# Loads in order of first use with all norm scales in one array, and scores of two heads as two row tiles

## The diff under test

At the start: the eleven scale vectors and the convolution weights, until now 15 loads, are laid into one array on the host and loaded by one DMA. The key half of `w_xkv` is loaded in two parts, each with its own semaphore, between the two tiles of `mem`. The first two tiles of `x` are loaded ahead of all of `w_in`; both wait for the memory transposes.

In phase B: `qz` and the step `stage` that fills it are gone. The scores of the two heads of a pair are products over 64 rows, taken straight from `qT` and `kT`: the even head on rows 0 to 63, the odd one on rows 64 to 127, interleaved. Score PSUM grows to hold two heads (five banks in `att`, was four), and `X` shrinks from two banks to one; so the second half of the output projection waits until the first is read out, and `turn_h` becomes two steps. There are four buffers of probabilities (were two). `ORDER` has four score steps for a tile, not eight.

```diff
         for b in range(2):
             sp.dma_start(m.xin[b][:], d.mem[b * P:(b + 1) * P, :]).then_inc(mem_in[b], 16)
-        (15 loads of scales and convolution weights; w_xkv in two halves)
+            if b == 0:
+                sp.dma_start(m.gains[:], d.gains).then_inc(gains, 16)
+            memory_weights(b)
+        memory_weights(2)
+        sp.wait_ge(m_tr, MT)
+        sp.wait_ge(m_sq, MT)
+        for b in range(2):
+            sp.dma_start(m.xin[b][:], rows(d.x, b)).then_inc(x_in[b], 16)
         for i, (a, b) in enumerate(IN_PARTS):
             sp.dma_start(m.w_in[:, :, a:b], d.w_in[:, a:b].rearrange("(k p) n -> p k n", p=P)).then_inc(win_in[i], 16)
-            if i == 0:
-
-                sp.wait_ge(m_tr, MT)
-                sp.wait_ge(m_sq, MT)
-                for b in range(2):
-                    sp.dma_start(m.xin[b][:], rows(d.x, b)).then_inc(x_in[b], 16)
...
-ORDER = [("stage", 0, 0), ("norm_q", 0, 2), ("choose", 0, 3), ("values", 6, 1),
-         ("scores", 0, 0), ("project_b", 0, 1), ("turn_q", 0, 2), ("rank", 0, 3), ("turn_p", 7, 1), ("scores", 1, 0),
-         ("values", 7, 1), ("scores_x", 0, 2), ("norm_a", 0, 1), ("turn_p", 0, 0), ("project_b", 1, 1),
-         ("scale_a", 0, 1), ("weigh_x", 0, 2), ("values", 0, 0), ("turn_a", 0, 1), ("scores", 2, 0), ("turn_x", 0, 2),
-         ("stage", 1, 0),
-         ("project_a", 0, 1), ("turn_p", 1, 0), ("values_x", 0, 2), ("values", 1, 0), ("scores", 3, 0),
-         ("project_a", 1, 1), ("convolved", 0, 0), ("turn_p", 2, 0), ("project_x", 0, 2), ("values", 2, 0),
-         ("scores", 4, 0), ("turn_h", 0, 1), ("turn_p", 3, 0), ("project_x", 1, 2), ("square_r", 0, 2),
-         ("values", 3, 0), ("scores", 5, 0),
-         ("query", 0, 1), ("turn_p", 4, 0), ("turn_r", 0, 2), ("values", 4, 0), ("scores", 6, 0),
-         ("query", 1, 1), ("mean_q", 0, 1), ("turn_p", 5, 0), ("route", 0, 2), ("values", 5, 0), ("turn_p", 6, 0),
-         ("scores", 7, 0), ("scale_r", 0, 2)]
+ORDER = [("norm_q", 0, 2), ("choose", 0, 3), ("values", 6, 1),
+         ("scores", 0, 0), ("turn_q", 0, 2), ("rank", 0, 3), ("turn_p", 7, 1), ("values", 7, 1),
+         ("project_b", 0, 1), ("scores_x", 0, 2), ("norm_a", 0, 1), ("turn_p", 0, 0),
+         ("scale_a", 0, 1), ("weigh_x", 0, 2), ("values", 0, 0), ("turn_a", 0, 1), ("scores", 1, 0), ("turn_x", 0, 2),
+         ("project_a", 0, 1), ("turn_p", 1, 0), ("values_x", 0, 2), ("values", 1, 0),
+         ("project_b", 1, 1), ("project_a", 1, 1), ("convolved", 0, 0), ("turn_p", 2, 0), ("project_x", 0, 2),
+         ("values", 2, 0), ("scores", 2, 0), ("turn_h", 0, 1), ("turn_p", 3, 0), ("project_x", 1, 2), ("turn_h", 1, 1),
+         ("square_r", 0, 2), ("values", 3, 0),
+         ("query", 0, 1), ("turn_p", 4, 0), ("turn_r", 0, 2), ("values", 4, 0), ("scores", 3, 0),
+         ("query", 1, 1), ("mean_q", 0, 1), ("turn_p", 5, 0), ("route", 0, 2), ("values", 5, 0), ("turn_p", 6, 0),
+         ("scale_r", 0, 2)]
...
+            def some(head, at, to):
+                own, first = slice(head * HEAD, (head + 1) * HEAD), key - head * WINDOW
+                return nc.tensor.matmul(att[:, at:to], m.qT[own, pair, rows(tile)], m.kT[own, pair, first + at:first + to],
                                         start=True, stop=True)
+
+            some(0, *even[0])
+            if even[1:]:
+                some(1, *odd[0]).then_inc(odd_mm, 1)
+                some(1, *odd[1])
+                pe.wait_ge(odd_mm, (tile.t - BAND_TILES + 1) * PAIRS + pair + 1)
+                some(0, *even[1]).then_inc(sc_mm, 2)
+            else:
+                for at, to in odd:
+                    last = some(1, at, to)
+                last.then_inc(sc_mm, 2)
...
         def project_b(c, tile):
-            after(pe, qxT_a if c else qxn_v, tile)
+            if c:
+                pe.wait_ge(x2_v, part(tile, 0))
+            else:
+                after(pe, qxT_a, tile)
```

More of the change, by code:

```diff
@@ L58 @@
 SLOT_BYTES = KD * SLOT_COLS * 4
+GAINS = 4 * KD + 2 * CS + 4 + CONV_W * CS
 def expert_weights(eng, m, d, i, e):
@@ L141, in lay_out @@
     m.before = s.put("before", [P, P])
[L142 to L152, removed]
+    m.gains = s.put("gains", [P, GAINS])
+    sizes = (KD, KD, KD, KD, CS, CS, 1, 1, 1, 1, CONV_W * CS)
+    (m.g_mix, m.g_x, m.g_ffn, m.g_mem, m.g_a, m.g_b, m.g_xq, m.g_xk, m.g_q, m.g_k, m.conv_w) = (
+        m.gains[:, sum(sizes[:i]):sum(sizes[:i + 1])] for i in range(len(sizes)))
+    m.conv_w = m.conv_w.rearrange("p (j c) -> p j c", j=CONV_W)
     m.seen = s.put("seen", [P, E])
@@ L227, in lay_out @@
     return m
-N_GAINS = 7 + 4 + CONV_W
 IN_PARTS = ((3 * D_ATT, N_IN), (0, 2 * D_ATT), (2 * D_ATT, 3 * D_ATT))
@@ L243, in phase_a @@
     consts = sem("a_consts")
-    gains, g_mem_in = sem("a_gains"), sem("a_g_mem_in")
-    wxkv_in = [sem(f"a_wxkv_in{i}") for i in range(2)]
+    gains = sem("a_gains")
+    wxkv_in = [sem(f"a_wxkv_in{i}") for i in range(3)]
     win_in = [sem(f"a_win_in{i}") for i in range(3)]
@@ L273, in _, with memory_weights @@
     def _(sp):
+        keys, values = slice(0, D_X), slice(D_X, 2 * D_X)
+        parts = [(k, keys) for k in (slice(0, KD // 2), slice(KD // 2, KD))] + [(slice(0, KD), values)]
+        w_xkv = d.w_xkv.rearrange("(k p) n -> p k n", p=P)
+        def memory_weights(i):
+            k, at = parts[i]
+            sp.dma_start(m.w_xkv[:, k, at], w_xkv[:, k, at]).then_inc(wxkv_in[i], 16)
         for b in range(2):
             sp.dma_start(m.xin[b][:], d.mem[b * P:(b + 1) * P, :]).then_inc(mem_in[b], 16)
-        with nc.allow_non_contiguous_dma(reason="a gain to a partition"):
-            sp.dma_start(m.g_mem[:], d.norm_mem_g.rearrange("(k p) -> p k", p=P)).then_inc(g_mem_in, 16)
@@ L354, in mem_product @@
             for k in range(KD):
+                if half == 0 and b == 0 and k % 4 == 0:
+                    pe.wait_ge(wxkv_in[k // 4], 16)
                 last = nc.tensor.matmul(kvp[b][half], xm[b][:, k, :], m.w_xkv[:, k, half * D_X:(half + 1) * D_X],
@@ L367, in _ @@
         for half in range(2):
-            pe.wait_ge(wxkv_in[half], 16)
+            if half:
+                pe.wait_ge(wxkv_in[2], 16)
             for b in range(MT):
@@ L452, in copy_out @@
             act.wait_ge(tr, t1)
-            act.wait_ge(g_mem_in, 16)
+            act.wait_ge(gains, 16)
             for k in range(KD // 2, KD):
@@ L476, in _ @@
             nc.scalar.activation(m.vx[:, b, :], kvp[b][1], ACT.Copy, scale=m.ssm[:, b:b + 1]).then_inc(m_v, 1)
-        act.wait_ge(gains, 16 * N_GAINS)
+        act.wait_ge(gains, 16)
         for b in range(MT):
@@ L549, in copy_out @@
             last.then_inc(done, 1)
-        dve.wait_ge(g_mem_in, 16)
+        dve.wait_ge(gains, 16)
         for b in range(MT):
@@ L575, in _ @@
         norm(0, 1, x_sq, x_ms)
-        dve.wait_ge(gains, 16 * N_GAINS)
+        dve.wait_ge(gains, 16)
         nc.vector.tensor_scalar(m.g_q[:], m.g_q[:], HEAD ** -0.5, None, ALU.mult)
@@ L682, in phase_b @@
     px = s.put("px", [P, XH, MEM])
+    w_r = s.put("w_r", [P, KD, E])
+    b_r = s.put("b_r", [P, E])
     sqq = yaT[:].rearrange("p k t -> p (k t)")
@@ L686, in phase_b @@
     s.at = m.own
-    qz = s.put("qz", [P, HEADS, P])
     ybs = s.put("ybs", [P, CS, P])
-    p = [s.put(f"p{b}", [P, WINDOW]) for b in range(2)]
+    p = [s.put(f"p{b}", [P, WINDOW]) for b in range(4)]
     pt = s.put("pt", [P, WINDOW])
@@ L696, in phase_b @@
     pxT = s.put("pxT", [P, 2 * XH, P])
-    w_r = s.put("w_r", [P, KD, E])
-    b_r = s.put("b_r", [P, E])
     neg_half = s.put("neg_half", [P, XH])
@@ L718, in phase_b @@
     assert s.at <= nc.sbuf_usable_end, s.at
-    att = psum("b_att", [P, 2048])
-    ps, ptp, po = att[:, 0:WINDOW], att[:, 1024:1024 + WINDOW], att[:, 1024 + WINDOW:1024 + WINDOW + P]
-    X = psum("b_x", [P, 1024])
+    att = psum("b_att", [P, 2560])
+    ps = [att[:, odd * WINDOW:(odd + 1) * WINDOW] for odd in range(2)]
+    ptp, po = att[:, 1536:1536 + WINDOW], att[:, 1536 + WINDOW:1536 + WINDOW + P]
+    X = psum("b_x", [P, 512])
     Y = psum("b_y", [P, 1024])
@@ L732, in phase_b @@
         sem(x) for x in ("sc_mm", "sc_v", "ex_a", "at_mm", "pt_a", "av_mm", "o_v"))
-    qz_v = sem("qz_v")
+    odd_mm = sem("odd_mm")
     yb_p, x_in, x2_in = sem("yb_p"), sem("bx_in"), sem("x2_in")
@@ L804, in load_x @@
                 sp.wait_ge(x2_in, tile.m * 16)
-                sp.wait_ge(th_mm, tile.m)
+                sp.wait_ge(th_mm, 2 * tile.m)
                 sp.wait_ge(sq2_a, tile.m)
@@ L809, in load_x @@
                 sp.wait_ge(sc_mm, HEADS * TILES)
-                sp.wait_ge(qz_v, 2 * TILES)
                 sp.wait_ge(yb_p, TILES)
@@ L859, in _ @@
         nc.clear_and_free_semaphores(m.done_sems)
-        nc.gpsimd.memset(qz[:], 0.0).then_inc(zeroed, 1)
         nc.gpsimd.memset(neg_half[:], -0.5).then_inc(consts, 1)
@@ L867, in _ @@
         nc.gpsimd.memset(xb[:], 0.0).then_inc(zeroed, 1)
-        pool.wait_ge(zeroed, 2)
+        pool.wait_ge(zeroed, 1)
```

(81 more changed lines are left out.)

## The computation

```python
h = rmsnorm(x, norm_mix_g)
q, k, v, bg, cg, xv = split(h @ w_in)            # q, k, v: 8 heads x 64
s = q_norm(q) @ k_norm(k).T * 64**-0.5 + rel_bias  # own chunk of 64 and 8 chunks before
y_a = softmax(s) @ v
y_b = bg * conv3(cg * xv)
x = x + concat(rmsnorm(y_a), rmsnorm(y_b)) @ w_out
x = x + cross_attention(rmsnorm(x), rmsnorm(mem))  # 4 heads x 128, 256 memory tokens, w_xkv, w_xq, w_xo
x = x + moe(rmsnorm(x))                            # 32 experts, top 4, clamped SwiGLU
```

## Baseline

| | before |
|---|---|
| median of 3 runs | 2513.02 us (2511.11 to 2515.59) |
| profiled execution, its own time | 2511.19 us |
| its span in the profile | 2509.6 us |
| TensorE busy | 2386.8 us (95%) |
| VectorE busy | 926.2 us (37%) |
| ScalarE busy | 588.7 us (23%) |
| TensorE busy in 0 to 20 / 20 to 40 / 40 to 60 us | 10.16 / 20.00 / 13.75 us |
| TensorE busy in 480 to 850 us | 349.77 of 370 us |
| TensorE busy in 850 to 1000 us | 126.80 of 150 us |

### Profiler output for the unedited kernel

The page is one execution under the profiler, slowest core; times in us unless marked ns, Lnnn a source line. Parts: engine busy times, 40 slices in busy tenths (PEclk is TensorE's granted clock), DMA queues, the critical chain, the costliest instruction groups (busy, mean ns, idle before and its releaser), DMA issues.

```text
span 2509.6 us, 59838 instructions
## 1 busy us (share of the span) xinstructions
PE 2386.8 (95%) x24540; PEld 2050.3 (82%) x24541; DVE 926.2 (37%) x2551; ACT 588.7 (23%) x1425; POOL 268.6 (11%) x328
## 2 busy tenths in 40 slices
PE   7999998899999879999999999999999999999997
PEld 4768775455555549999999999999999999999996
DVE  1323232344444334455445443443343332222221
ACT  2112111233443312332232222212211121111111
POOL 0000001011111120111111111110111000001100
PEclk9999999999999989999999999999999999999998
DMA  8500003200011637999999988888887776766530
GB/s 314 63 14 17 0 1 148 90 34 35 35 41 37 193 109 276 367 371 369 370 379 353 342 293 299 298 295 283 275 273 266 254 255 223 228 224 225 195 123 16
DMA packets 240034, 500.68 MB, mean 200 GB/s; under 512 B 16760, under 2 KB 19344, under 8 KB 239904
## 3 DMA queue, kind: packets, MB, share of 16 engines
q1 hardware_dynamic: 223568, 452.90, 50.2%
q0 software_dynamic: 16336, 45.83, 8.8%
HBM read 461.07 MB, written 33.42 MB: 197 GB/s over the span
## 4 chain that ended last, share of the span: by engine, by line
PE 75%; issue 2%; DVE 2%; ACT 1%; DMA 1%; POOL 0%; DVEq 0%; ACTq 0%; SPq 0%; POOLq 0%
PE c_gu L1568 38%; PE c_gu L1588 19%; PE b_x L988 2%; PE b_x L1003 2%; PE b_att L944 2%; PE c_y L1534 2%; PE c_tr L1527 2%; PE b_y L1045 2%; PE b_x L981 1%; PE b_att L961 1%; DMA w_out_sb<-in_w_out 1%; PE b_att L952 1%; PE b_y L1019 1%; PE b_y L1037 1%; ACT px L1144 0%
## 5 line engine op out<-in xcount | busy, mean ns | idle before, releaser
L1568 PE MATMUL c_gu<-xT,w 128*64 128x96 f32 (+12 forms) x12544 | 965.9, 273 | 33.6 <-issue 31.9
L1568 PEld LDWEIGHTS c_gu<-xT,w 128*64 128x64 f32 (+1 forms) x12544 | 952.8, 157 | 43.1 <-issue 42.3
L1588 PE MATMUL c_gu<-aT,w 128*64 128x96 f32 (+12 forms) x6272 | 486.7, 272 | 1.4 <-issue 1.3
L1588 PEld LDWEIGHTS c_gu<-aT,w 128*64 128x64 f32 (+1 forms) x6272 | 470.5, 153 | 9.3 <-issue 7.6
L1705 ACT ACTIVATE sg<-g 128x256 f32<-128x256 f32 x256 | 106.8, 417 | 866.7 <-DVE g L1747 866.7
L1732 DVE TENSOR_SCALAR y<-c_y,cur 128x512 f32<-128x512 f32 x128 | 93.0, 747 | 543.0 <-PE c_y L1534 541.5
L1747 DVE TENSOR_SCALAR g<-c_gu,bg 128x256 f32<-128x256 f32 x256 | 123.5, 483 | 360.9 <-PE c_gu L1568 357.5
L1710 ACT ACTIVATE yT<-c_gu,bd 128x256 f32<-128x256 f32 x256 | 121.4, 474 | 329.3 <-PE c_gu L1588 329.3
L388 PE MATMUL a_cv<-hT,w_in_sb 128*128 128x128 f32 x1536 | 175.9, 277 | 1.3 <-DVE hT L547 1.3
L388 PEld LDWEIGHTS a_cv<-hT,w_in_sb 128*128 128x128 f32 x1536 | 174.6, 194 | 1.7 <-DVE hT L547 1.7
L124 POOL DMA_INDIRECT xg<-h_rows,idx x66 | 63.9, 968 | 797.1 <-PE c_tr L1527 429.5
(11 more groups left out here) (274 smaller groups left out, 1773.0 us busy)
## 6 DMA issues: line engine op xcount, KB each, us to landing
w<-in_w_gate_up SPq DMA_DIRECT2D x128, 2048.0 KB, 10.2
w<-in_w_down SPq DMA_DIRECT2D x64, 2048.0 KB
xin<-in_x SPq DMA_DIRECT2D x16, 512.0 KB, 3.7
w_in_sb<-in_w_in SPq DMA_DIRECT2D x1, 6144.0 KB, 18.2
w_xkv_sb<-in_w_xkv SPq DMA_DIRECT2D x2, 2048.0 KB, 13.8
w_in_sb<-in_w_in SPq DMA_DIRECT2D x1, 4096.0 KB, 30.2
w_out_sb<-in_w_out SPq DMA_DIRECT2D x1, 4096.0 KB, 25.6
xin<-xin SPq DMA_DIRECT2D x8, 512.0 KB, 2.9
```

The source lines that it names most:

```text
L1568: last = nc.tensor.matmul(gup[at:at + m_, j % 4, half * UNIT:half * UNIT + n], w[i][:, k, c + 2 * at + half:c + 2 * (at + m_):2], xT[:, k, ...
L1588: last = nc.tensor.matmul(gup[at:at + m_, i % 4, 0:n], w[s_][:, k, c + at:c + at + m_], aT[:, k, 0:n], start=(k == 0), stop=(k == FS - 1))
```

## On the chip

The kernel now needs 2.2% more time.

The changed kernel took 2568.58 us (median of 4 runs, 2566.78 to 2569.78) where the kernel before took 2512.07 us, now also the median of 4: a ratio of 1.0224, 95% interval 1.0206 to 1.0242, so 2.2% slower. The profiled execution took 2569.2 us, its span is 2567.6 us against 2509.6.

What follows compares the result with a forecast made beforehand. TensorE was taken to bound the kernel almost everywhere. From 2513 us, 5.5 at the start and about 4 in phase B (about 28 saved, 20 plus about 4 given back) came off, phase C nothing: about 2504 us, range 2489 to 2517.

Steps and rivals of the forecast that it cites:

- Start: Kernel start: key weights in two parts and x in front shorten TensorE's waits for loads; gain about 5.5 us.
- Scores: Phase B scores: two row halves run at once, saving 3 to 4 us a full-band tile; with the query wait about 28.
- the wait for the padded query: Phase B, TensorE's wait for the zero-padded query of the scores, 1.11 us: claimed to go.
- What is given back in new waits: Phase B: new waits at values 6, 7, 0, rank step and query; 3 us a tile, 20 in all, about 4 at the end.
- The one at the query: Phase B: wait at the query that the one-bank X was expected to add, 0.6 us.
- The way to the other side: Phase B scores: row halves don't overlap, 22 us not saved, new gaps remain; about 2526 us; chance of slower 0.17.

## Looking back

### Why the prediction was wrong

**The main cause.** The change took from TensorE the products that it ran while ScalarE and VectorE worked on cross attention. The kernel before had 3.6 us of output projection (project_b, its second half) between transposing head 0's probabilities and using them in the step "values". With `X` cut to one bank, that second half must wait for the first to be read out, and was put elsewhere. The kernel before with only this one step moved took 2552.68 us instead of 2511.46, a ratio of 1.0163 (1.0130 to 1.0195), and it shows the same wait of 4.17 us at values 0, where 0.74 us stood. That is 41 of the 56 us by which the whole change is slower. With the first project_b put into the gap in the changed kernel, the ratio to the kernel before fell from 1.0224 to 1.0049. The first project_b had been moved too: before, its 3.6 us ran between the scores of head 0 and the transposed cross queries (turn_q), and now it stands behind values 7, where a wait of 2.94 us came up. That this move and the lost scores make the wait at 7 is read from the two traces; no run tried it alone.

**The sum, from the two traces.** Phase B left TensorE idle for 98.7 us instead of 52.6: +46. The scores were busy 66.6 us before, and 41.7 us in a run of the changed kernel with unused products put into the two waits, which held the clock up: -25. TensorE's busy time rose by 16 nevertheless, so work at the lower clock cost about 41 (16 + 25, an estimate that lays all other change in busy time on the clock). The start gave -5 and phase C +1. Together +58, the difference of the spans.

**Start, predicted -5.5 us: right in size, half wrong in the way.** The wait for x fell from 4.97 to 1.15 us, close to the 3.5 us foreseen. The first product did not start 2 us sooner but 1.8 later (15.50 for 13.72 us), as the second memory tile came behind the first key weights; it ran faster (8.68 for 10.08 us), so the next product was only 0.4 us late. The rest came by the first instruction of phase B, 5.3 us earlier. The kernel before with the new loads alone had a ratio of 0.9974 (0.9954 to 0.9995).

**Scores, predicted 3 to 4 us a tile and, with the wait for the padded query, about 28 in all: right in the way, and close in size.** A pair cost 1.68 us for 2.36 (1.62 predicted), which is 2.7 us a tile of full band and a little under the forecast. In all it was more: 25 us of scores at full clock and 6.6 us of waits for the query went. The two row halves ran together. The Trainium skill, TensorEngine Tiling (Array Packing), section "Gotcha 1: PSUM Pressure", says that row tiles can't use one PSUM bank at the same time; no run here tried it, and the wait inside the pair is how this kernel keeps to it.

**What is given back in new waits, predicted 3 us a tile and 24 in all: this step failed.** TensorE's idle time in phase B rose by 46 us although 6.6 us of waits for the query had gone, so the new waits came to about 53 us (an estimate). The step "values" multiplies a head's transposed probabilities with its values, once ScalarE has copied them. The prediction had values 6, 7 and 0 each waiting about 0.75 us, near the length of ScalarE's copy (0.69). That held for values 6 (0.78 us). The waits at 7 and 0 were 2.94 and 4.17 us. Its evidence was a gap in which ScalarE was free. It didn't ask what stands in ScalarE's queue ahead of the copy: two exponentials and the copy of the cross queries at 7; the maximum, four exponentials and a square at 0. It saw that the scores no longer covered this, and missed that the second project_b, 3.6 us, was also gone from there. For the first project_b it put a wait of 1.2 us ahead of the rank step. None came there: the long wait stands a step on, at values 7. The one at the query came (0.55 us a tile, 0.6 predicted).

**No term for the clock.** The prediction priced waits and left products at full speed. In the tile from 669.30 to 739.43 us, 70.1 us long where 59.5 had been, the work behind the two waits took 6.7 us more than at full clock (values 7 +0.53, project_b +2.06, values 0 +0.54, turn_a +0.46, the scores +1.25, turn_x +0.93, project_a +0.96). With unused products in the two waits the kernel took 2538.91 us instead of 2568.58: about 30 us of the loss is that clock. The rest of the 41 us of the sum above is not shown by a run.

**The way to the other side** that the prediction named, row halves that don't overlap (2526 us), was not the one that happened. The range ended at 2517, below even that 2526, so it left out a rival that the prediction itself had priced.

**What stays open.** That one moved step brings back most of the loss (1.0224 to 1.0049) is shown; the wait at values 7 is not cured by any order tried. With the transposes of heads 0 and 7 (turn_p) both issued earlier the kernel took 2581.34 us, and the waits turned up at the steps behind: 2.55 us at project_b and 4.77 us at turn_a. With that of head 0 alone it took 2565.52 us. Whether some order makes the cheaper scores a gain, with one bank for `X`, was not found out.

### What to carry to other kernels

In a schedule that interleaves several tiles, price a moved product by what runs beneath it: list what every other engine must finish between its old neighbours, in queue order, and compare that with the TensorE work left there. Here a wait went when one step was issued earlier and came back at the next step: work was missing, and no order of that queue alone gave it back. Every saving on TensorE in such a stretch also takes away cover, and where the clock falls behind a wait, as here, the wait costs more than its own length.

### What the runs showed of the hardware

- A wait of 2.94 us of an otherwise busy TensorE was followed by slower products: values at 1.33 for 0.80 us, project_b at 5.66 for 3.60 us. Behind the wait of 4.17 us the granted clock was 0.59 (689 to 700 us). The same kernel with the waits filled had 1.00 from 500 to 800 us.
- The slow products didn't always start right behind the wait: after one of 2.95 us, in the kernel with the first project_b moved, values took 0.80 us and only the next product 3.45 for 1.89.
- Two products of 32-bit floats on 64 rows each, on different halves of the array and interleaved, took 1.68 us for 2 x 640 columns, where two products over 128 rows took 2.36 us. Scaled by columns, 768 for 1,280, it would have been 1.42 (an estimate).
